# Two gate tiles multiplied among the turns and scores, mixing weights turned later, exponentials and divisions at other tiles

### Which function is being tuned?

```python
z = x @ w_in                                   # 320 x 1024 @ 1024 x 4608
q, k, v, u, vs, ga, gb = jnp.split(z, SPLIT_POINTS, axis=-1)   # 5 of 512, 2 of 1024 columns
sc = jnp.einsum('bnqhd,bnkhd->bnhqk', qc, kb) * (A_HEAD_DIM ** -0.5) + bias   # 8 heads
o = jnp.einsum('bnhqk,bnkhd->bnqhd', jax.nn.softmax(sc, axis=-1), vb)
un, vn = jax.nn.gelu(u), layer_norm(jax.nn.gelu(vs), mlp_ln_g, mlp_ln_b)
w = w_s[:, :L, :L] * jnp.tril(jnp.ones((L, L), w_s.dtype))
ob = un * (jnp.einsum('gts,bnsgc->bntgc', w, vn) + b_s)
m = jax.nn.sigmoid(ga) * (o @ w_branch_a) + jax.nn.sigmoid(gb) * (ob @ w_branch_b)
...                                            # output projection, 64 experts, final gate
```

### What does the change do?

On PE the order of the stage becomes: turns of k, scores of the first group, turns of v, gate tile 20 (`FIRST_T`) in bank 6, turns of vs, scores of the second group, turns of the mixing weights (banks 2 and 3 in place of 6 and 7), first half of the third group, gate tile 21 in bank 1, second half of the third group, gate tiles 22 and 23; the loop does the last 12 gate tiles. DVE and ACT programs are reordered to go with it; maxima, exponentials, divisions and the statistics of vs move to other gate tiles, and the Gelu table is loaded by an instruction of its own.

```diff
@@ -374,6 +374,7 @@
         BRANCH_ORDER = (0, 2, 1, 3, 4, 6, 5, 7)
         CHUNK_STEPS = N_IN // CH // 2
         FIRST_STEPS = (S0 + JW) * P // CH // 2
+        FIRST_T = 4 * FIRST_STEPS
         WL = 32
 
         block = ctx.enter_context(nc.Block())
@@ -664,31 +665,38 @@
             for t in range(3):
                 act.wait_ge(tok_ps, t + 1)
                 nc.scalar.activation(k_tok[0:ROWS[t], t, :], PS[0:ROWS[t], 4 + t, :], ACT.Copy).then_inc(tok_ready_act, 1)
+            def high_next(tile):
+                for half in range(2):
+                    high(tile + 2, half, WL * ((tile + 2) // 4 + 1), True)
+
+            nc.scalar.preload_act_table(ACT.Gelu_apprx_tanh)
+            act.wait_ge(half_used, 2 * FIRST_T + 2)
+            nc.scalar.activation(zt[:, GATE_A[0], :], PS[:, 6, 0:TOK], ACT.Copy).then_inc(proj_free, 1)
             for t in range(3):
                 act.wait_ge(tok_ps, 7 + t)
-                nc.scalar.activation(vn[0:ROWS[t], t, :], PS[0:ROWS[t], (6, 7, 4)[t], :], ACT.Gelu_apprx_tanh)\
+                nc.scalar.activation(vn[0:ROWS[t], t, :], PS[0:ROWS[t], (7, 4, 5)[t], :], ACT.Gelu_apprx_tanh)\
                     .then_inc(tok_ready_act, 1)
+            high_next(FIRST_T)
             act.wait_ge(proj_free, 4 + FIRST_STEPS * 4)
             nc.scalar.activation(obT, obT, ACT.Gelu_apprx_tanh).then_inc(gelu_u, 1)
 
 
             group = ((prob1, P), (prob0, P), (probs, DH))
-            for i in range(4 * (CHUNK_STEPS - FIRST_STEPS)):
-                tile = 4 * FIRST_STEPS + i
-                for half in range(2):
-                    high(tile + 2, half, WL * ((tile + 2) // 4 + 1), True)
+            for i in range(1, 4 * (CHUNK_STEPS - FIRST_STEPS)):
+                tile = FIRST_T + i
+                high_next(tile)
                 act.wait_ge(half_used, 2 * tile + 2)
                 place = GATE_A[i] if i < KD else GB0 + i - KD
                 nc.scalar.activation(zt[:, place, :], PS[:, i % 4, 0:TOK], ACT.Copy).then_inc(proj_free, 1)
-                if i // 4 < 3:
-                    t = i // 4
+                if 2 <= i < 13:
+                    t = min((i - 2) // 4, 2)
                     pr, n = group[t]
-                    if i % 4 == 0:
+                    if (i - 2) % 4 == 0:
                         act.wait_ge(negmax_ready, t + 1)
-                    for h in (2 * (i % 4), 2 * (i % 4) + 1):
+                    for h in {10: (0, 1), 11: (2, 3, 4), 12: (5, 6, 7)}.get(i, (2 * ((i - 2) % 4), 2 * ((i - 2) % 4) + 1)):
                         last = nc.scalar.activation(pr[:, h, :], pr[:, h, :], ACT.Exp, bias=snegmax[0:n, t, h:h + 1],
                                                     accum_out=ssum[0:n, t, h:h + 1])
-                    if i % 4 == 3:
+                    if h == HEADS - 1:
                         last.then_inc(exp_done, 1)
                 if i == 12:
                     norm_std(2)
@@ -965,10 +973,6 @@
                     for half in range(2):
                         low(4 * i + b + 2, half, b + 2)
 
-            dve.wait_ge(prep_ps, 3)
-            nc.vector.tensor_copy(wsT.rearrange("p g s -> p (g s)"), PS[:, 6:8, :].rearrange("p b s -> p (b s)"))\
-                .then_inc(prep_ready, 1)
-
             dve.wait_ge(bias_loaded, 16 * 6)
             nc.vector.memset(prob1[64:P, :, 192:256], MASKED)
             after(step(nc.vector.memset(prob0[64:P, :, 64:P], MASKED)))
@@ -986,7 +990,16 @@
                 nc.vector.tensor_copy(v_tok[0:ROWS[t], t, :], PS[0:ROWS[t], (7, 4, 5)[t], :]).then_inc(tok_ready_dve, 1)
             dve.wait_ge(score_ps, 2)
             scores(prob0, PS[:, 0:2, :].rearrange("p b (i k) -> p (b i) k", i=4), 1)
+            def low_next(tile):
+                for half in range(2):
+                    low(tile + 2, half)
+
             for w in range(2):
+                if w:
+                    low_next(FIRST_T)
+                    dve.wait_ge(prep_ps, 3)
+                    nc.vector.tensor_copy(wsT.rearrange("p g s -> p (g s)"), PS[:, 2:4, :].rearrange("p b s -> p (b s)"))\
+                        .then_inc(prep_ready, 1)
                 dve.wait_ge(score_ps, 3 + w)
                 for par in range(2):
                     nc.vector.scalar_tensor_tensor(
@@ -1010,14 +1023,14 @@
                     .then_inc(prob_ready, 1)
 
             dve.wait_ge(score_ready, 6)
-            for i in range(4 * (CHUNK_STEPS - FIRST_STEPS)):
-                if i < 3:
-                    maximum(i)
-                if i == 5:
+            for i in range(1, 4 * (CHUNK_STEPS - FIRST_STEPS)):
+                if 2 <= i < 5:
+                    maximum(i - 2)
+                if i == 7:
                     divide(0)
-                if i == 9:
+                if i == 11:
                     divide(1)
-                if i == 11:
+                if i == 6:
                     dve.wait_ge(tok_ready_act, 6)
                     norm_statistics(vn, AW)
                 if i >= 13:
@@ -1028,8 +1041,7 @@
                         after(inverse_std(2))
                     after(centred)
                     scale(vn, mlpvec, i - 13)
-                for half in range(2):
-                    low(4 * FIRST_STEPS + i + 2, half)
+                low_next(FIRST_T + i)
             divide(2)
 
             dve.wait_ge(mix_ps, 1)
@@ -1377,6 +1389,12 @@
                             pe.wait_ge(w_low, 2 * (4 * i + b) + half + 1)
                             products(PS[:, b, 0:TOK], 2 * (b % 2) + half, 4 * half, half == 0, half == 1).then_inc(half_used, 1)
 
+            def tile_in(tile, bank):
+
+                for half in range(2):
+                    pe.wait_ge(w_low, 2 * tile + half + 1)
+                    products(PS[:, bank, 0:TOK], 2 * (tile % 2) + half, 4 * half, half == 0, half == 1).then_inc(half_used, 1)
+
             def rows_of(first, t, bank):
 
                 for j in range(JW):
@@ -1390,17 +1408,11 @@
                 return zt[64 * (h % 2):64 * (h % 2) + 64, tile + h // 2, c]
 
             project(0, FIRST_STEPS, proj_free)
+            pe.wait_ge(prep_ready, 2)
+            for t in range(3):
+                rows_of(K0, t, 4 + t)
+
             pe.wait_ge(proj_free, 4 + 4 * FIRST_STEPS)
-            pe.wait_ge(wsmask_ready, 1)
-            pe.wait_ge(prep_ready, 2)
-            for g in range(8):
-                ins = pe.transpose(PS[:, 6 + g // 4, P * (g % 4):P * (g % 4 + 1)], ws[:, g, :], ident[:, :])
-            ins.then_inc(prep_ps, 1)
-            for t in range(3):
-                if t == 2:
-                    pe.wait_ge(prep_ready, 3)
-                rows_of(K0, t, 4 + t)
-
             pe.wait_ge(q_turned, 3)
             for h in range(HEADS):
                 par, i = h % 2, h // 2
@@ -1411,21 +1423,26 @@
                 if t:
                     pe.wait_ge(tok_ready_act, t)
                 rows_of(V0, t, (7, 4, 5)[t])
-            for t in range(3):
-                if t < 2:
-                    pe.wait_ge(*((tok_ready_act, 3), (tok_ready_dve, 1))[t])
-                else:
-                    pe.wait_ge(tok_ready_dve, 2)
-                rows_of(S0, t, (6, 7, 4)[t])
+            pe.wait_ge(tok_ready_act, 3)
+            tile_in(FIRST_T, 6)
+            for t in range(3):
+                pe.wait_ge(tok_ready_dve, t + 1)
+                rows_of(S0, t, (7, 4, 5)[t])
             pe.wait_ge(score_ready, 1)
             for h in range(HEADS):
                 ins = pe.matmul(PS[:, h % 2, P * (h // 2):P * (h // 2 + 1)],
                                 query(h, 0), head(K0, h, slice(0, P)), start=True, stop=True)
             ins.then_inc(score_ps, 1)
+            pe.wait_ge(wsmask_ready, 1)
+            for g in range(8):
+                ins = pe.transpose(PS[:, 2 + g // 4, P * (g % 4):P * (g % 4 + 1)], ws[:, g, :], ident[:, :])
+            ins.then_inc(prep_ps, 1)
+            pe.wait_ge(proj_free, 4 + FIRST_T + 1)
             pe.wait_ge(tok_ready_act, 6)
-            pe.wait_ge(tok_ready_dve, 3)
             for w in range(2):
                 if w:
+                    pe.wait_ge(score_ready, 2)
+                    tile_in(FIRST_T + 1, 1)
                     pe.wait_ge(score_ready, 4)
                 for h in range(4 * w, 4 * w + 4):
                     par, i = h % 2, h // 2
@@ -1433,8 +1450,10 @@
                         ins = pe.matmul(PS[0:DH, 4 + 2 * par + i % 2, 256 * c:256 * c + n], query(h, 2), key,
                                         start=True, stop=True)
                 ins.then_inc(score_ps, 1)
-            pe.wait_ge(score_ready, 2)
-            project(FIRST_STEPS, CHUNK_STEPS, proj_free, FIRST_STEPS)
+            pe.wait_ge(prep_ready, 3)
+            tile_in(FIRST_T + 2, 2)
+            tile_in(FIRST_T + 3, 3)
+            project(FIRST_STEPS + 1, CHUNK_STEPS, proj_free, FIRST_STEPS + 1)
 
             pe.wait_ge(ln_done, 6)
             pe.wait_ge(proj_free, 4 + 4 * CHUNK_STEPS)
```

### What does the profiler show before the change?

The page is one execution under the profiler, slowest core; times in us unless marked ns, Lnnn a source line. Parts: engine busy times, 40 slices in busy tenths (PEclk is TensorE's granted clock), DMA queues, the critical chain, the costliest instruction groups (busy, mean ns, idle before and its releaser), DMA issues.

```text
span 859.6 us, 13593 instructions
## 1 busy us (share of the span) xinstructions
PE 824.4 (96%) x5015; PEld 569.5 (66%) x5015; DVE 384.4 (45%) x854; ACT 270.2 (31%) x504; POOL 33.3 (4%) x50
## 2 busy tenths in 40 slices
PE   4999899999989999999999999999999999999997
PEld 4999799989977755554654654654644654644596
DVE  6435575747558714224224314314414404414485
ACT  2335466744434621211211211211211220220363
POOL 2001100000001220000000000000000000000000
PEclk9999999999999999999999999999999999999998
DMA  7596424538843069999999999999999999999201
GB/s 233 177 258 195 157 89 152 170 116 278 326 146 148 1 280 404 408 385 385 422 383 380 425 389 376 426 385 383 425 382 383 422 386 383 422 388 375 84 1 62
DMA packets 66041, 249.01 MB, mean 290 GB/s; under 512 B 5856, under 2 KB 37040, under 8 KB 41440
## 3 DMA queue, kind: packets, MB, share of 16 engines
q1 hardware_dynamic: 64848, 244.70, 72.4%
q0 software_dynamic: 1152, 3.95, 1.6%
q10 hardware_dynamic: 16, 0.02, 0.0%
HBM read 245.62 MB, written 3.03 MB: 289 GB/s over the span
## 4 chain that ended last, share of the span: by engine, by line
PE 85%; DVE 7%; DMA 3%; ACT 2%; SPq 1%; issue 1%; ACTq 0%; PEldq 0%; DVEq 0%
PE PS L1636 26%; PE PS L1367 18%; PE PS L1652 13%; PE PS L1666 9%; PE PS L1605 9%; PE PS L1751 2%; DMA weight_ring<-in_w_in_dram 1%; PE PS L1645 1%; DMA weight_ring<-in_shared_w_dram 1%; DMA expert_ring<-in_ln_in_b_dram 1%; PE PS L1613 1%; DVE split L941 1%; PE PS L1332 1%; DVE xs L905 1%; DVE parts L1197 1%
## 5 line engine op out<-in xcount | busy, mean ns | idle before, releaser
L1636 PE MATMUL PS<-expert_ring,z 128*64 128x512 f32 x1024 | 223.7, 594 | 0.0
L1367 PE MATMUL PS<-parts,split 128*128 128x320 f32 x1344 | 199.4, 310 | 2.8 <-DVE parts L1056 1.2
L1367 PEld LDWEIGHTS PS<-parts,split 128*128 128x128 f32 x1344 | 197.2, 188 | 4.2 <-issue 3.1
L1636 PEld LDWEIGHTS PS<-expert_ring,z 128*64 128x64 f32 x1024 | 71.9, 137 | 139.1 <-issue 138.8
L1652 PE MATMUL PS<-expert_ring,z 128*64 128x512 f32 x512 | 115.4, 603 | 0.8 <-ACT z L799 0.8
L941 DVE TENSOR_TENSOR split<-weight_ring,split 128x512 fp32r<-128x512 f32 x106 | 73.5, 705 | 85.6 <-ACT split L641 85.3
L1237 DVE TENSOR_TENSOR split<-PS,split 128x512 fp32r<-128x512 f32 x64 | 44.3, 692 | 144.1 <-ACT split L804 143.6
L641 ACT ACTIVATE split<-weight_ring 128x512 fp32r<-128x512 f32 x112 | 69.6, 631 | 108.0 <-PE PS L1367 87.2
L795 ACT ACTIVATE z<-PS 128x256 f32<-128x256 f32 x32 | 12.3, 385 | 276.2 <-PE PS L1636 276.2
L1224 DVE SCALAR_TENSOR_TENSOR z<-PS,z 128x256 f32<-128x256 f32 x32 | 15.5, 484 | 182.3 <-ACT z L795 182.3
L1605 PEld LDWEIGHTS PS<-marks,parts 128*128 128x128 f32 x640 | 78.7, 191 | 14.0 <-issue 13.8
(11 more groups left out here) (231 smaller groups left out, 544.9 us busy)
## 6 DMA issues: line engine op xcount, KB each, us to landing
expert_ring<-in_exp_w_dram SPq DMA_DIRECT2D x192, 1024.0 KB, 10.0
weight_ring<-in_w_in_dram SPq DMA_DIRECT2D x36, 512.0 KB, 4.4
weight_ring<-in_w_out_dram SPq DMA_DIRECT2D x8, 512.0 KB, 5.1
expert_ring<-in_ple_w_gate_dram SPq DMA_DIRECT2D x2, 2048.0 KB, 10.2
weight_ring<-in_w_branch_a_dram SPq DMA_DIRECT2D x4, 512.0 KB, 4.1
weight_ring<-in_w_branch_b_dram SPq DMA_DIRECT2D x4, 512.0 KB, 4.1
weight_ring<-in_shared_w_dram SPq DMA_DIRECT2D x4, 512.0 KB, 7.3
xs<-in_x_prompt_dram SPq DMA_DIRECT2D x2, 512.0 KB, 4.4
```

The costliest lines, as they stand in the source:

```text
L1367: ins = pe.matmul(out, w[:, wp, :], xT[:, xp, k0 + k, :], start=(start and k == 0 and (wp, xp) == (0, 0)), stop=(stop and k == 3 and wp == 1))
L1636: ins = pe.matmul(PS[c, 2 + j, :], xgT[:, k, P * j + 64 * e:P * j + 64 * e + 64], w13(j, e, k), start=(k == 0), stop=(k == KD - 1))
```

### How fast was the old version?

| | before |
|---|---|
| median of 3 runs, us | 860.06 |
| lowest and highest run, us | 857.85, 860.24 |
| span of the profiled execution, us | 859.6 |
| PE busy, share of the span | 824.4 us, 96% |
| DVE, ACT busy, share of the span | 45%, 31% |
| share of the chain that ended last: PE, DVE, DMA, ACT | 85%, 7%, 3%, 2% |
| mean granted clock of PE (1 is full) | 0.994 |
| `low`, one half tile on DVE (line 941), mean ns | 705 |
| `high`, one half tile on ACT (line 641), mean ns | 631 |
| landing of one load of `w_in` (line of transfers), median us | 4.4 |

### What was predicted before the run?

The prediction took PE to bound the kernel, busy 11.33 of 15.60 us in the stage and 56.56 of 56.60 us over the gate tiles. Removing its four waits gave 860.06 - 4.1 = 856.0 us, range 854.3 to 858.8.

### Faster or slower?

New time over old: 0.9942, so faster.

| | before | after |
|---|---|---|
| median, us | 860.06 (7 runs, 857.85 to 861.97) | 854.53 (7 runs, 853.77 to 857.68) |
| ratio after to before, 95% interval | | 0.9942 [0.9925, 0.9960] |
| span of the profiled execution, us | 859.6 | 852.2 |

The kernel became faster by 0.58%, 5.0 us by the ratio.

What follows compares the result with a forecast made beforehand.

Steps and rivals of the forecast that it cites:

- all listed waits: Stage between the projection loops: PE's four waits for DVE or ACT, 1.6 + 1.2 + 1.0 + 0.4 us, go, about 4.1 us.
- PE's own work stays the same: Whole change: it takes no work from PE and adds none, placing work needing no DVE or ACT result before each wait.
- What can be given back in the gate tiles, by late splits: Splits of tiles 22 to 24 move among the adds; tile 23's ready about 0.5 us early, tile 24's about 0.9 us.
- The case against the forecast: Gate tiles: late splits and slipping weight loads lose PE the whole 4.1 us, time 860.3 us; within 0.3% had chance 0.20.
- Behind the gate tiles the chain simply starts earlier: After the gate tiles: the chain is unchanged and starts earlier, so 860.06 - 4.1 = 856.0 us.

### Why was the prediction right?

The main cause of the gain, 5.0 us by the ratio of the runs, is that PE no longer waits in the stage of turns and scores: the stretch from the first projection loop to the end of the gate tiles fell from 72.28 to 67.50 us, by 4.78 us, and PE is busy in all of the 17.93 us in which turns, scores and two gate tiles now run. The step that the forecast rests on, that all listed waits go, came out; its sum was a little small for the stretch, and part of what the stretch gained is not seen in the whole kernel.

- *All four waits of PE, 4.2 us in sum, should go, about 4.1 us.* Right, all four are absent after. (Why 4.1 was taken from 4.2 is not said.) With the two gate tiles put back behind the stage, and all else changed, PE waited 1.7 us for DVE's copies of v and 1.6 us for DVE's adds, the stretch was 71.36 us, and the kernel took 859.06 us against 854.53. With the turns of the mixing weights put back in front alone, the waits of 1.0 us for ACT's last copy and 0.4 us for DVE's copy returned, the stretch was 69.34 us, and the kernel took 856.71 us. So both parts are needed: without the tiles the stretch gains 0.92 us, without the later turns of the mixing weights 2.94 us, and the other 0.92 us of the 4.78 come only with both.
- *PE's own work stays the same, so the gain is 4.1 us.* This term was a little small for the stretch, which gained 4.78 us. PE's busy time in the stage, less the gate tiles, fell as well, from 11.33 to 17.93 - 7.08 = 10.85 us, with the same products: four turns behind a wait took 0.62 us and 0.44 us in an unbroken row, eight turns of vs spread between copies 1.23 us and, as eight of a row of twelve, 0.87 us. A wait of PE can thus cost more than its row in the waits says: the mixing weights in front brought back 1.4 us of listed waits and cost 1.84 us. It need not: with the second of the two gate tiles moved behind the third group, a listed wait of 1.6 us cost 1.52 us. The Trainium skill (Perfetto Trace Analysis, Tensor Engine Instruction (MATMUL, LD_WEIGHTS)) says that PE's end times are estimated by the profiler, not observed; no run here shows how far they are off. Its page TensorE: Matmul & The Clock Gate (Step-by-step: what each phase is for) says that one product's drain is covered by the next one's fill in a stream, and not when it stands alone; the turns above go that way, but no run here takes drain and fill apart.
- For the whole kernel the 4.1 us were not too small. The interval of the ratio is 3.4 to 6.5 us. Each run also lists the granted clock of PE, as a mean over the run, and at one and the same listed clock (0.992, 0.993, 0.995, 0.996 or 0.997) the medians of the runs after and of the 25 runs of the kernel before that were taken with the experiments differ by 3.6 to 4.2 us, for instance 858.0 and 854.27 us at 0.996. Of the 7 runs after, 4 list 0.996 or more, of those 25 runs 8. This is an estimate from one to three runs after at each value, but by it part of the 5.0 us goes with the clock, and less reached the end of the kernel than the stretch gained; the last point but one shows where some of it can have gone. That the measured time, 854.53 us, lies 1.5 us under the predicted 856.0 is therefore not shown to come from the change.
- *What can be given back in the gate tiles, by late splits.* Right that it stays small: it was nothing. A gate tile took 3.54 us before and after. The splits of tiles 23 and 24 were ready 0.6 us early, where the prediction had estimated 0.5 and 0.9 us. The three exponentials in each of two late tiles held nothing up: the new softmax places alone, in the kernel before, gave a stretch of 72.28 us and 859.93 us. The case against the forecast, that PE would lose the whole 4.1 us again there, did not come; its 860.3 us are 0.2 us more than 856.0 + 4.1.
- *Behind the gate tiles the chain simply starts earlier.* Right from the shared experts on: to the last expert step all six traces agree within 0.08 us. Between the gate tiles and there it is not shown. This part took 0.86 us more after than before and varies from 107.50 to 109.14 us over the traces, for two reasons that the traces show. One is a wait of PE for ACT, before and after:

```profile
PE PS L1533 <- ACT z L734: 3.5, 1, 3.5
PE PS L1552 <- ACT z L742: 4.7, 1, 4.7
```

  In ACT's order the copy that PE waits for stands behind splits of the shared experts' weights, and the loads of these go out on SP behind the load of one small vector, whose issue took 7.26 us before and 8.13 us after (start, length, line):

```profile
228.51 7.26 SPq L482 DMA_DIRECT2D z<-in_router_bias_dram  x1
222.41 8.13 SPq L483 DMA_DIRECT2D z<-in_router_bias_dram  x1
```

  So 1.2 us of the gain were lost here between these two traces. But with the softmax places alone, which leave PE's program as before, the wait was 4.2 us, and in the other three 3.7 to 3.9 us, so how much of this the change brings is open. The other reason is the clock: the 24 turns behind this wait took 5.38 us in two traces (gate tiles all behind the stage; mixing weights in front), where the granted clock from 240 to 270 us was 0.89, and 4.17 to 4.51 us in the other four, where it was 0.94.
- The profiled executions differ by 7.4 us because that of before was longer in two places outside what the change touches: 1.4 us ahead of the stage and 2.0 us in the last part. The trace with the softmax places alone, which has the same PE program as before, lacks both but for 0.2 us. The runs, not these two spans, give the gain.

### What carries over to other kernels?

Where a stage of small dependent products stands between two loops of long ones, list PE's waits in it and move whole tiles of the next loop into the gaps: a tile helps if its inputs are ready, a PSUM bank is free for it, and it is at least as long as what the other engine still has to do (here 3.54 us against waits of 1.7 and 1.6 us; a shorter piece was not tried). Work whose result is needed late, like the mixing weights here, should not stand at the front where its copy holds a bank. Check that the engine that prepares the next tiles keeps its lead; here 0.6 us was enough. Look also at the next wait for a load behind the stage: what PE gains ahead of it arrives only if the load is issued earlier too. The Trainium skill (Perfetto Trace Analysis, Optimization Strategy) names interleaving of regimes as a way where the most-contended engine changes over time. Here PE was the busiest engine on both sides (in the stage before 11.33 us of 15.60, DVE 9.74), and moving the two tiles was still worth 3.86 of the 4.78 us.

### What was not expected of the hardware?

The first eight transposes of the program took 1.97 us in the trace of before and 1.09 us after, by the same code, while the windows list the granted clock as full in both. The timeline of PE before, then after:

```profile
14.57 1.97 PE L1332 MATMUL PS<-ident,xs 128*128 128x128 f32 x8 [0.60 <-DVE xs L915]
```
```profile
14.55 1.09 PE L1344 MATMUL PS<-ident,xs 128*128 128x128 f32 x8 [1.61 <-DVE xs L923]
```

The three traces with 1.97 us there have the longest time up to the stage (93.11 to 93.88 us), the three with 1.09 or 1.51 us the shortest (92.13 to 92.65 us). What makes the difference is open.

A loss of the clock does show in the last expert step of the trace before. The timelines of before and of after, and the window of before, columns as in the earlier trace rows:

```profile
796.68 8.80 PE L1652 MATMUL PS<-expert_ring,z 128*64 128x512 f32 x32 [0.77 <-ACT z L799]
...
790.00:806.00 16.00, 14.23 (x60) 4.95 (x57) 2.56 (x4) 3.25 (x6) 0.00 (x0) 0.89 0.60 244
```
```profile
791.32 7.10 PE L1671 MATMUL PS<-expert_ring,z 128*64 128x512 f32 x32 [0.77 <-ACT z L807]
```

The 32 products took 8.80 us with a mean granted clock of 0.89 in that window, so partly at the lower of the two levels, 1.2 GHz; in the five other traces they took 7.10 us. PE had waited 1.0 us for DVE and 0.77 us for ACT just ahead of them, in the traces without the loss too, so those waits alone do not bring it about. Such a loss is 1.7 us, a third of the gain studied here. It came in one of two traces with the same PE program, so that it is absent after is not shown to be the change's doing.
